# Feed-forward gate and up products with the weights stationary, and the norm's scale spread over partitions

**Profile.** One profiled execution on the slowest core, in us unless ns is written; L12 is line 12 of the kernel. 1 busy time (PEld: TensorE's weight loads), 2 busy tenths in 40 slices (PEclk: granted clock), 3 DMA queues, 4 the chain that ended last, 5 costly groups with the idle time before them and its releaser, 6 DMA issues.

```text
span 2914.4 us, 42673 instructions
## 1 busy us (share of the span) xinstructions
PE 2878.7 (99%) x18226; PEld 2486.5 (85%) x18226; DVE 1607.1 (55%) x1850; ACT 1340.4 (46%) x1527; POOL 72.6 (2%) x173
## 2 busy tenths in 40 slices
PE   7999999999999999999999999999999999999998
PEld 7979888888988888898998899888888888888886
DVE  5564765656656556554555466554654544544444
ACT  6442543544554454444445454444444444444443
POOL 5000000001000000000000000000000000000000
PEclk9999999999999999999999999999999999999999
DMA  7443444566665656656656566666666666666664
GB/s 212 130 142 113 131 132 123 164 190 186 227 195 183 189 157 192 195 165 193 174 160 202 166 172 175 197 194 194 192 186 195 188 193 188 188 189 206 192 194 151
DMA packets 356178, 518.30 MB, mean 178 GB/s; under 512 B 18288, under 2 KB 137220, under 8 KB 355220
## 3 DMA queue, kind: packets, MB, share of 16 engines
q1 hardware_dynamic: 355220, 512.37, 59.2%
q0 software_dynamic: 768, 3.20, 0.4%
HBM read 513.39 MB, written 2.11 MB: 177 GB/s over the span
## 4 chain that ended last, share of the span: by engine, by line
PE 98%; DVE 1%; ACT 1%; DMA 0%; issue 0%; SPq 0%; DVEq 0%; ACTq 0%
PE gp L1618 23%; PE gp L1620 23%; PE gp L1619 23%; PE gp L1627 7%; PE gp L1628 7%; PE gp L1629 7%; PE ps L1794 4%; PE ps L1676 1%; PE ps L1751 1%; PE ps L1782 1%; DMA gain<-in_norm_g 0%; PE ps L1736 0%; PE ps L1772 0%; DVE w_lo L1029 0%; PE ps L1987 0%; PE ps L2004 0%
## 5 line engine op out<-in xcount | busy, mean ns | idle before, releaser
L1029 DVE TENSOR_TENSOR w_lo<-w_raw,w_hi 128x1024 fp32r<-128x1024 f32 (+2 forms) x976 | 1166.7, 1202 | 965.9 <-ACT w_hi L641 961.2
L641 ACT ACTIVATE w_hi<-w_raw 128x1024 fp32r<-128x1024 f32 (+2 forms) x976 | 1011.3, 1041 | 1114.4 <-PE gp L1620 887.5
L1618 PE MATMUL gp<-w_hi,h_hi 128*128 128x512 f32 x2112 | 832.9, 394 | 1.5 <-DVE w_lo L1029 1.5
L1620 PE MATMUL gp<-w_lo,h_hi 128*128 128x512 f32 x2112 | 822.6, 390 | 0.0
L1619 PE MATMUL gp<-w_hi,h_lo 128*128 128x512 f32 x2112 | 822.3, 389 | 0.0
L1627 PE MATMUL gp<-h_hi,w_hi 128*128 128x256 f32 x1696 | 486.9, 287 | 2.4 <-DVE h_lo L1094 2.4
L1628 PE MATMUL gp<-h_lo,w_hi 128*128 128x256 f32 x1696 | 472.7, 279 | 0.0
L1629 PE MATMUL gp<-h_hi,w_lo 128*128 128x256 f32 x1696 | 472.5, 279 | 0.0
L1618 PEld LDWEIGHTS gp<-w_hi,h_hi 128*128 128x128 f32 x2112 | 396.6, 188 | 83.9 <-DVE w_lo L1029 1.9
L1620 PEld LDWEIGHTS gp<-w_lo,h_hi 128*128 128x128 f32 x2112 | 396.5, 188 | 83.2
L1619 PEld LDWEIGHTS gp<-w_hi,h_lo 128*128 128x128 f32 x2112 | 396.7, 188 | 80.6 <-issue 0.5
(11 more groups left out here) (283 smaller groups left out, 1784.6 us busy)
## 6 DMA issues: line engine op xcount, KB each, us to landing
w_raw<-in_w_in SPq DMA_DIRECT2D x384, 512.0 KB, 4.2
w_raw<-in_w_ffn_gate SPq DMA_DIRECT2D x88, 512.0 KB, 4.4
w_raw<-in_w_ffn_up SPq DMA_DIRECT2D x88, 512.0 KB, 4.5
w_raw<-in_w_ffn_down SPq DMA_DIRECT2D x88, 512.0 KB, 4.2
w_raw<-in_w_in SPq DMA_DIRECT2D x136, 256.0 KB, 3.2
w_raw<-in_w_in SPq DMA_DIRECT2D x128, 192.0 KB, 3.1
w_raw<-in_w_mem_kv SPq DMA_DIRECT2D x32, 512.0 KB, 4.3
w_raw<-in_w_o SPq DMA_DIRECT2D x32, 512.0 KB, 4.3
```

The costliest lines, as they stand in the source:

```text
L641: act.activation(in_slot(w_hi, n), w_raw[:, slot, 0:size], ACT.Copy).then_inc(sem("hi_done"), 1)
L1029: dve.tensor_tensor(in_slot(w_lo, n), w_raw[:, slot, 0:size], in_slot(w_hi, n).bitcast(F32), ALU.subtract)\
L1618: pe.matmul(o, xh, wh, start=(k == 0), stop=False)
L1620: ins = pe.matmul(o, xh, wl, start=False, stop=(k == last_k))
```

**Timings so far.**

- time, median of 3 runs: 2923.42 us (2919.89 to 2923.65)
- profiled execution, its own time: 2916.12 us
- its span in the trace: 2914.4 us, granted TensorE clock 0.998
- TensorE matmul busy: 2878.7 us (99%)
- TensorE weight load busy: 2486.5 us (85%)
- VectorE busy: 1607.1 us (55%)
- ScalarE busy: 1340.4 us (46%)
- DMA, mean over the span: 178 GB/s
- chain of work that ended last: TensorE 98%, VectorE 1%, ScalarE 1%

**Reference program.**

```python
x = x + mixed @ w_out
h2 = rms_norm_2(x, norm2_w)
x = x + (silu(h2 @ w_ffn_gate) * (h2 @ w_ffn_up)) @ w_ffn_down
return rms_norm_2(x, final_norm_w)
```

**Modification.** Gate and up become wide blocks, so their results have the columns on the partitions, as the down product wants them; the turns of `f_t` go. The root of the norm is now needed along the free dimension: two diagonal matrices of it are multiplied once by a matrix of ones into PSUM (`scale_spread`), and ScalarE copies that to `scale_cols`, in the space of `gain`. VectorE multiplies the gate's PSUM buffer by it, ScalarE takes Silu in place, VectorE multiplies by the scale once more and then by the up block's PSUM buffer. `f_hi` and `f_lo` come straight from `f_t`. The load of the last norm's `gain` moves from the start of the down product to its ninth unit.

```diff
     phase("ffn", [b for i in range(NF) for b in (
-        Block("w_ffn_gate_2", KD, "rows", 512 * i, "h", "ffn_gate", i),
-        Block("w_ffn_up_2", KD, "rows", 512 * i, "h", "ffn_up", i))])
+        Block("w_ffn_gate_2", KD, "wide", 512 * i, "h", "ffn_gate", i),
+        Block("w_ffn_up_2", KD, "wide", 512 * i, "h", "ffn_up", i))])
...
+        scale_cols, scale_diag = gain[:, 0:T], f_t[:, 0, 0:T]
...
+        def by_tile(v):
+
+            return v.rearrange("p (a b) -> p a b", b=T)
...
-                if name in ("o", "o2", "ffn_down"):
-                    sp.wait_ge(sem("norm_rows"), 4 * ("o", "o2", "ffn_down").index(name) + 4)
-                    load_gain({"o": "norm1_w_2", "o2": "norm2_w_2", "ffn_down": "final_norm_w_2"}[name])
-                run(unit, name)
+                if name in ("o", "o2"):
+                    sp.wait_ge(sem("norm_rows"), 4 * ("o", "o2").index(name) + 4)
+                    load_gain({"o": "norm1_w_2", "o2": "norm2_w_2"}[name])
+                for n in units_of(name):
+                    if n == first[phases["ffn_down"][0]] + 8:
+
+                        wait_evacuated(sp, phases["ffn_down"][0] - 1)
+                        load_gain("final_norm_w_2")
+                    unit(n)
...
+                if kind == "ffn_gate":
+                    wait_evacuated(act, m)
+                    act.activation(f_t[:, 0, :], f_t[:, 0, :], ACT.Silu).then_inc(sem("ffn_silu"), 1)
                     return
...
-                elif kind == "ffn_gate":
-
-                    act.wait_ge(sem("scale_ready"), 1)
-                    wait_evacuated(act, m - 1)
-                    for t in range(2):
-                        ins = act.activation(f_t[:, 0, t * 512:(t + 1) * 512], g[:, t * 512:(t + 1) * 512], ACT.Silu,
-                                             scale=stat[:, 8 + t:9 + t])
-                    ins.then_inc(done, 1)
...
+                    if n == first[m0] + 3:
+                        act.wait_ge(sem("scale_spread"), 1)
+                        act.activation(scale_cols, psA[:, 0:T], ACT.Copy).then_inc(sem("scale_cols"), 1)
                     if n == first[m] + TURN_AT and m0 < m <= m1 and (m - m0) % 2 == 0:
-                        cross_high(tiles4(f_hi, (m - m0) // 2 - 1))
+                        wait_evacuated(act, m - 1)
+                        act.activation(tiles4(f_hi, (m - m0) // 2 - 1), f_t[:, 1, :], ACT.Copy).then_inc(sem("f_hi"), 1)
...
+                if kind == "ffn_up":
+                    dve.wait_ge(sem("ffn_silu"), a + 1)
+                    link(dve.tensor_tensor(by_tile(f_t[:, 0, :]), by_tile(f_t[:, 0, :]), each(scale_cols, 4, T), ALU.mult))
...
+                elif kind == "ffn_gate":
+
+                    if a == 0:
+                        dve.wait_ge(sem("scale_cols"), 1)
+                    dve.wait_ge(sem("unit_used"), last_unit(m) + 1)
+                    dve.tensor_tensor(by_tile(f_t[:, 0, :]), by_tile(g), each(scale_cols, 4, T), ALU.mult).then_inc(done, 1)
                 elif kind == "ffn_up":
-                    wait_evacuated(dve, m - 1)
-                    for t in range(2):
-                        part = slice(t * 512, (t + 1) * 512)
-                        ins = dve.scalar_tensor_tensor(f_t[:, 1, part], g[:, part], stat[:, 8 + t:9 + t], f_t[:, 0, part],
-                                                       ALU.mult, ALU.mult)
-                    ins.then_inc(done, 1)
+                    dve.tensor_tensor(f_t[:, 1, :], f_t[:, 0, :], g, ALU.mult).then_inc(done, 1)
...
+                        for t in range(2):
+                            ins = dve.tensor_scalar(scale_diag[:, t * P:(t + 1) * P], ident[:], stat[:, 8 + t:9 + t], None, ALU.mult)
+                        ins.then_inc(sem("scale_diag"), 1)
                     if n == first[m] + TURN_AT and m0 < m <= m1 and (m - m0) % 2 == 0:
                         i = (m - m0) // 2 - 1
-                        cross_low(tiles4(f_lo, i), tiles4(f_hi, i))
+                        dve.wait_ge(sem("f_hi"), i + 1)
+                        dve.tensor_tensor(tiles4(f_lo, i), f_t[:, 1, :], tiles4(f_hi, i).bitcast(F32), ALU.subtract)\
+                            .then_inc(sem("f_lo"), 1)
...
-                phases["ffn_down"][0]: ("cross_lo", CROSS["ffn"], 4)}
+                phases["ffn_down"][0]: ("f_lo", 0, 4)}
...
-                    if n == first[m] + TURN_AT and m0 < m <= m1 and (m - m0) % 2 == 0:
-                        i = (m - m0) // 2 - 1
-                        wait_evacuated(pe, m - 1)
-                        turn_rows(CROSS["ffn"] + i, halves(f_t[:, 1, :]))
+                    if n == first[m0] + 3:
+
+                        pe.wait_ge(sem("cross_lo"), CROSS["norm2_w_2"] + 4)
+                        pe.wait_ge(sem("scale_diag"), 1)
+                        pe.matmul(psA[:, 0:T], ones[:], scale_diag, start=True, stop=True).then_inc(sem("scale_spread"), 1)
```

More of the change, by code:

```diff
@@ L160 @@
 HN_FILL = {4: (2, 2, 4), 2: (1, 1, 2)}
-CROSS = {"norm_g": 0, "merged": 4, "norm1_w_2": 8, "merged_2": 12, "norm2_w_2": 16, "ffn": 20}
+CROSS = {"norm_g": 0, "merged": 4, "norm1_w_2": 8, "merged_2": 12, "norm2_w_2": 16}
 def build(nc, dram, out):
@@ L648, in evacuate @@
                     return
+                if kind == "ffn_gate":
+                    wait_evacuated(act, m)
+                    act.activation(f_t[:, 0, :], f_t[:, 0, :], ACT.Silu).then_inc(sem("ffn_silu"), 1)
+                    return
                 act.wait_ge(sem("unit_used"), last_unit(m) + 1)
```

**Predicted.** TensorE was taken to bound the feed-forward stretch, so only its time was counted: 2923.4 + 0 (new form) - 9.7 (turns) + 0.6 (spread matmul) = 2914.3 us. The prediction was 2914.5 us, range 2910 to 2933.

**Outcome.** The kernel needs nearly the same time, 0.3% more.

The kernel after takes 2929.11 us (median of ten, 2925.61 to 2932.19) where the kernel before took 2920.94 us in the same series: 1.003 times as long, 95% interval 1.0021 to 1.0038. It is slower by about 8 us. One of the ten executions of before, at 6713.33 us, lies far off the rest, and without it the median of before is 2919.89.

The account below looks back on a forecast made before the run.

Parts of the forecast that it names:

- What bounds the stage: Feed-forward stretch: TensorE sets the end with gapless matmuls, VectorE and ScalarE about half busy, so only TensorE's time counts.
- VectorE's longer evictions: Gate and up blocks: whole 1024 columns and a second product per pair fit within 22 us, off the path.
- The turns and the spread: Feed-forward: removing eleven batches of eight turns saves 0.88 us each, 9.7 in all; the spread matmul costs 0.6 us.
- the term 0 for the new form: Gate and up: 4224 matmuls of 256 columns at 113.3 ns take 478.7 us, as 2112 of 512 columns did.
- The 2932 us named for this case: Gate and up: all 4224 matmuls at the slow pace, 17.6 us more against 9.1 saved; slower overall had chance 0.26.
- two chances in three for faster: Whole kernel: chance 0.66 of a faster time, beside 0.08 within 0.2% and 0.26 slower.

**Why the prediction was wrong.**

The forecast was 2914.5 us, 9 faster, by the sum 0 for the matmuls' new form, 9.7 us saved on the turns of `f_t`, 0.6 spent on the spread matmul. The kernel came out about 8 us slower: 2929.11 us where before took 2920.94 in the same series.

**What bounds the stage: right.** TensorE was busy in all 498.6 us of the gate and up stage after, at a granted clock of 1.00, while VectorE worked 267 and ScalarE 212 of them; TensorE waited for no other engine. VectorE's longer evictions cost nothing.

**The turns and the spread: right.** With the eleven batches of turns taken away and the rows form kept, the kernel took 2909.44 us where before took 2920.37 in the same series, and its trace has 9.9 us less in the feed-forward, in line with the forecast 11 x 0.88 = 9.7 us. The spread matmul took 0.43 us out of the stream in the trace, where 0.6 was the estimate; what it did to the pace behind it is another matter.

**The step that failed: "I expect the quick pace throughout", the term 0 for the new form.** A stream of 256-column matmuls, each with its own weight load, ran in this kernel at one of two paces, 113.3 or 117.8 ns from start to start. The prediction read both from the trace and chose the quick one, since it was commoner and had held in the longest unbroken stretch. After the change 4176 of the stage's 4224 starts ran at 117.8 ns: the 48 ahead of its eight turns and the 4128 behind the spread matmul. That is 4176 x 4.4 ns = 18 us in place of 0, nearly twice the 9.7 that the turns gave back, and it is the main cause of the slower time. The 2932 us named for this case, 8.6 above the time it started from, had the right size: the kernel came out 8.2 us above the one before.

**What set the slow pace: the change's own spread matmul.** In the trace after, the 48 starts just ahead of it came at 113.3 ns; from it on they came at 117.8, and so it was in all four profiled kernels that have it. Nothing else in the stage holds that pace: with three useless 128-column turns put in two units later the kernel took 2911.20 us, with two more matmuls of the spread's kind 2911.04 us, both about 18 us less than the kernel after, and in both the stage's matmuls ran at the quick pace to its end beside the same evictions, copies and DMA. With the three turns in each of the eleven pairs the pace flipped at every one, quick and slow by turns, and the kernel took 2923.25 us. The pace came out alike in every execution, as far as times tell: the ten of the kernel after lie between 2925.61 and 2932.19 us, the nine with three turns between 2909.92 and 2915.67. So the new form itself costs no more than the old (two starts at 113.3 ns against one of 226.7), and with the three turns the change was worth the forecast 9 us (2911.20 against 2920.37), as the stream came out of its last interruption at the quick pace.

**Where the evidence was misread.** The prediction went by which pace was commoner in the trace before. It was hardly so: of the 96 stretches there with at least 18 such starts and a steady pace, 49 were quick and 47 slow. By starts it was 2778 to 1956, but 672 of the quick ones are the one long stretch near 1280 us. The program of that stretch is the same in all six kernels that were profiled, and it was quick in two and slow in four, so even the long stretch that was relied on was one throw. And a share of stretches says little on a stretch of 4128 starts that is set by a single interruption. With the pace open, the two outcomes lay 18 us apart on either side of no change, and two chances in three for faster was more than the rows bore out.

**What stays open.** What inside TensorE makes the two paces was not settled. The mark of the slow one is a weight load of 192 ns, one in three, where all are 188 at the quick pace. Which pace an interruption leaves can't be told from its kind. The three added turns flipped it at all eleven places, six times to quick and five times to slow; of ten batches of three turns in earlier phases of the trace before, six found the slow pace and all left the quick one, and of the four that found the quick pace three kept it. No run left the spread matmul out or moved it: that it set the slow pace is read from the change at its place, in four traces of four.

**What to carry to other kernels.**

Read the cost of a matmul from the distance between starts in an unbroken stream, not from its duration, and check whether one form shows more than one distance; if so, price the change at both before choosing. A long stream whose only interruption is one small matmul can be fixed at the worse pace by it, so look at the pace ahead of and behind that instruction in the trace. Trying the same interruption once more, or in another kind, is a cheap experiment: here three small turns cost 0.34 us and moved the time by 18.

**What the runs showed of the hardware.**

- One stream of 256-column float32r matmuls with a weight load each has two steady paces at the same granted clock of 1.00, 113.3 and 117.8 ns, which held over as many as 4128 starts. The 512-column form showed 226.7 ns in every unbroken stretch that was looked at. The Trainium skill, "TensorE: Matmul & The Clock Gate", section "Back-to-back issue gap", gives 262 cycles for 256 columns of an isolated warm matmul, an estimate of 109.2 ns by its formula; neither pace of this trace lies there, and the measured ones are used.
- Between steady stretches the pace changed at interruptions: a single matmul by ones turned quick (113.3 ns) into slow (117.8), and two of the same kind, or three turns, turned slow into quick. Eleven equal interruptions gave quick and slow strictly by turns, but a pace is not fixed by the program lines alone: one stretch of 672 starts in an earlier phase, the same in all six kernels, was quick in two traces and slow in four.
- Adding work to the engine that sets the end made the kernel faster: 0.34 us of turns took it from 2929.11 to 2911.20 us.
